# Row norms laid twice, the state space norm by pairs, and later rows in a fused two-block model

## What was changed

Seven things are done. Two columns are laid along the rows twice, over 512 elements, in the four main norms and in each group's state space norm. There VectorE scales 512 elements at once, and the weight `a_nw` moves into the rounding. The memory norm's rows stand one step later in the plan. The products of `w_xo` go in pairs, two to a bank, with one addition and one square for two tiles. The feed forward norm's rows come a turn later, and the first gate product's evacuation with them. In the layer norm TensorE subtracts the mean of pairs 4 and 6 by identity matmuls, VectorE's subtractions of 8 and 14 come between the scalings, and the row scale is laid twice in two banks, one copied to `T1(9)`. After layer norm 0 three products of `kv_w` go together instead of two.

```diff
+    def ln(self, layer):
+        self.step("ln", layer, "stat")
+        self.step("ln", layer, "sub", 4)
+        self.step("ln", layer, "rows")
+        self.step("ln", layer, "more")
+        self.step("ln", layer, "sub", 6)
+
+    def three(self, keys, name, src, evac):
...
+        for k0 in (0, CK):
+            self.chunks += [(name, m, k0, k0 + CK, 1) for m in range(3)]
+        self.used += 6
+        self.pump(first + 3)
+        self.ln(0)
+        self.pump(first + 4)
+        for j in range(2):
+            self.step("ln", 0, "pair", j)
+        for k1 in range(0, 16, 4):
+            for n, key in enumerate(keys):
+                i = first + 3 * (k1 // CK) + n
+                self.step("half", key, i, k1, k1 + 4, k1 // CK * CK, k1 % CK > 0)
+                if k1 % CK:
+                    self.pump(i + 5)
+                if k1 < 8:
+                    self.step("ln", 0, "pair", 2 + k1 // 4 * 3 + n)
+                if k1 == 12:
+                    self.evac(key, self.products[key])
+                self.slot()
...
     def pair(self, name, m, src, kt):
         i = self.use((name, m, 0, kt, 2))
+        bank, prior = self.big % 3, self.bigs[-3]
         for j in range(2):
             key = ("xo", m + j)
-            p = self.products[key] = dict(name=name, m=m + j, src=src, kt=kt, evac="res", at=j * kt)
-            self.number(key, p)
+            self.products[key] = dict(name=name, m=m + j, src=src, kt=kt, evac="pair", at=j * kt, bank=bank, prior=prior, col=j * S)
             self.step("half", key, i, 0, kt, 0, j == 1)
-            self.evac(key, p)
+        self.bigs.append(key)
+        self.big += 1
+        self.step("two", m)
+        self.low_parts()
+        self.lows += [("xlow", 2, m), ("xlow", 2, m + 1)]
         self.slot()
...
-    q.begin(("mem",), ["tok", "ms", "rows", "rb"], 2, 26)
+    q.begin(("mem",), ["tok", "ms", None, "rows", "rb"], 2, 26)
...
-    q.norm(2)
+    q.norm(2, 2)
...
+            if m == 0:
+                q.held_back = []
             q.product(("fg", m), "w_gate", m, 2, 16, "conv", K=3, cw="ffn_cw", ci=m)
+            if m == 0:
+                q.held_back = None
+                q.step("evac", ("fg", 0))
+                q.evacs.append((("fg", 0), ["convA", "gateA", "cB"]))
...
+        def rows_twice(to, columns):
+
+            rows(to[:, 0:S], columns, 2)
+            return rows(to[:, S:2 * S], columns, 2)
...
-                rows(to, SM(9), 2).then_inc(*pe_norm.up("rows", v))
+                rows_twice(to, SM(9)).then_inc(*pe_norm.up("rows", v))
...
-                rows(to, SM(19), 2).then_inc(*pe_ssm.up("nr", g))
+                rows_twice(to, SM(19)).then_inc(*pe_ssm.up("nr", g))
...
+            elif name == "sub":
+                to = free(("ln", layer, name, m, "c"))
+                w.wait_ge(*dve_ln.of("mu", layer))
+                for j in range(2):
+                    mm(to[:, half(j)], ident, XT[:, m + j, :], start=True, stop=False)
+                    last = mm(to[:, half(j)], ident, T1(7), start=False, stop=True)
...
+        def two(m):                                     # VectorE
+            w.wait_ge(*pe_prod.of(("xo", m + 1)))
...
+            pair = XT[:, m:m + 2, :]
+            dve.tensor_tensor(pair, pair, h2(banks[plan.products["xo", m]["bank"]][:, :]), ALU.add).then_inc(
+                *dve_ev.up(("xo", m + 1)))
...
-                for i in range(4):
-                    y = T2(YY[i // 2])[:, half(i % 2)]
-                    dve.scalar_tensor_tensor(y, y, pc("a_nw", 4 * g + i), from_bank("nr")[:, 0:S], ALU.mult,
-                                             ALU.mult).then_inc(
+                for hq in range(2):
+                    y = T2(YY[hq])
+                    dve.tensor_tensor(y, y, from_bank("nr")[:, :], ALU.mult).then_inc(
...
-                for m in (2, 6, 8, 12, 14):
-                    centred(m)
+                centred(2)
...
+                rstd = bank("ln", layer, "rows", "r")[:, 0:S]
+                if j > 1:
+                    w.wait_ge(*act_ln.of("more", layer))
+                    rstd = T1(9)
...
+        def two(m):                                     # GpSimd
...
+            square = T2(9 + m // 2 % 2)
+            if m == 0:
+                pool.tensor_copy(T2(8), square).then_inc(*pool_acc.up(2, 0))
+            else:
+                w.wait_ge(*pool_acc.of(2, m - 2))
+                pool.tensor_tensor(T2(8), T2(8), square, add).then_inc(*pool_acc.up(2, m))
```

More of the change, by code:

```diff
@@ L180, in __init__ @@
         self.last_of = {}
-        self.lowed = set()
     def give_bank(self, label, keep=False):
@@ L190, in step @@
     def step(self, kind, *what):
-        for b in BANKS.get((kind, what[-1] if what else None), ()):
+        for b in BANKS.get((kind, what[1] if kind == "ln" else what[-1] if what else None), ()):
             self.give_bank((kind, *what, b))
@@ L300, in low_parts @@
         self.lows = []
-    def two(self, keys, name, ms, src, evac):
-        for key, m in zip(keys, ms):
+    def ln(self, layer):
[5 more added lines that the diff above has]
+    def three(self, keys, name, src, evac):
+        for m, key in enumerate(keys):
             self.products[key] = dict(name=name, m=m, src=src, kt=16, evac=evac, at=0)
@@ L306, in two @@
             self.number(key, self.products[key])
+        first = self.used
         for k0 in (0, CK):
[L308 to L314, removed]
+            self.chunks += [(name, m, k0, k0 + CK, 1) for m in range(3)]
@@ L329, in project @@
         self.low_parts()
-    def low_now(self):
-        self.step("low", self.split - 1)
-        self.lowed.add(self.split - 1)
     def norm(self, v, gap=1, first=2):
         self.begin(("norm", v), ["sums", "rows"], gap, first)
-VERSION = {("wo", 1): 1, ("xo",): 2, ("dn", 3): 3}
+VERSION = {("wo", 1): 1, ("dn", 3): 3}
 LAYER = {("so", 3): 0, ("bo", 1): 1}
@@ L392, in make_plan @@
     q.begin(("mem",), [tile[k] for k in range(6, 14)] + [("L", 13)], 3)
-    q.begin(("mem",), ["tok", "ms", "rows", "rb"], 2, 26)
+    q.begin(("mem",), ["tok", "ms", None, "rows", "rb"], 2, 26)
     q.project("wo", "w_out", list(range(8, 16)), 8, part=1)
-    q.drain()
+    q.drain(1)
     for what in ("B", 14), ("B", 15), ("L", 14), ("L", 15):
@@ L451, in make_plan @@
             q.drain()
[L452 to L456, removed]
+    q.three([("bkv", m) for m in range(3)], "kv_w", 4, "bkv")
     q.begin(("mid", 1), [("x", m) for m in range(16)] + [None] * 12 + ["s"], 1, 1)
-    for m in (2, 3):
-        q.product(("bkv", m), "kv_w", m, 4, 16, "bkv")
+    q.product(("bkv", 3), "kv_w", 3, 4, 16, "bkv")
     q.drain(1)
@@ L468, in make_plan @@
     q.project("bo", "b_w_out", list(range(8, 16)), 8, part=1)
-    q.step("ln", 1, "stat")
-    q.step("ln", 1, "apply")
+    q.ln(1)
+    for j in range(8):
+        q.step("ln", 1, "pair", j)
     q.step("finish")
@@ L628, in program @@
     SPLIT_G = {0: "mix_g", 1: "xattn_g", 2: "ffn_g", 3: "final_g"}
-    SQUARE_ON = {0: "A", 1: "G", 2: "A", 3: "G"}
+    SQUARE_ON = {0: "A", 1: "G", 3: "G"}
     def version(key):
@@ L733, in half_of @@
             p = plan.products[key]
-            ps = banks[p["bank"]][:, 0:S]
+            col = p["col"] if "col" in p else 0
+            ps = banks[p["bank"]][:, col:col + S]
             slot = i % HL
@@ L788, in norm @@
                 w.wait_ge(*ld_con.of("con"))
-                if v:
+                if v == 2:
+                    w.wait_ge(*pool_acc.of(2, 12))
+                    w.wait_ge(*act_sq.of(2, 14))
+                elif v:
                     w.wait_ge(*pool_acc.of(v, 14))
@@ L793, in norm @@
                     w.wait_ge(*dve_norm.of("squares"))
-                first, last = (ACC[:, :], T1(9)) if v else (T2(11)[:, 0:S], T2(11)[:, S:2 * S])
+                parts = (ACC[:, :], T1(9)) if v else (T2(11)[:, 0:S], T2(11)[:, S:2 * S])
+                if v == 2:
+                    parts = [T2(i)[:, half(j)] for i in (8, 11) for j in range(2)]
                 for c in range(2):
-                    mm(to[:, c:c + 1], first[:, quarter(c)], ones[:, 0:1], start=True, stop=False)
-                    m = mm(to[:, c:c + 1], last[:, quarter(c)], ones[:, 0:1], start=False, stop=True)
+                    for i, part in enumerate(parts):
+                        m = mm(to[:, c:c + 1], part[:, quarter(c)], ones[:, 0:1], start=(i == 0), stop=(i == len(parts) - 1))
                 m.then_inc(*pe_norm.up("sums", v))
@@ L1119, in mid, with ln @@
                     *pe_ln.up("mid", layer))
-        def ln(layer, name):
+        def ln(layer, name, m=None):
             if name == "stat":
@@ L1138, in ln @@
                 m.then_inc(*pe_ln.up("cols", layer))
-            else:
+            elif name == "sub":
[4 more added lines that the diff above has]
+                    last = mm(to[:, half(j)], ident, T1(7), start=False, stop=True)
+                last.then_inc(*pe_ln.up("sub", layer, m))
+            elif name in ("rows", "more"):
```

(118 more changed lines are left out.)

## The computation

```python
# first block
x = x + hybrid_mixer(rmsnorm(x, mix_norm_g), ...)        # gated delta rule and block attention
x = x + cross_attention(x, rmsnorm(mem, mem_norm_g), ...) # w_xkv, w_xq, w_xo
x = x + conv_ffn(rmsnorm(x, ffn_norm_g), ...)             # w_gate, w_up, w_down
x = rmsnorm(x, final_norm_g)
# second block, layer 0: a state space mixer; layer 1: windowed attention
yg = y.reshape(bsz, seqlen, SSM_GROUPS, D_INNER // SSM_GROUPS)
yg = yg * rsqrt(mean(square(yg), -1) + EPS_2)
y = yg.reshape(bsz, seqlen, D_INNER) * norm_w             # then @ w_out
x = _layernorm(ALPHA * x + h, ln_g[layer], ln_b[layer])   # after each layer
k, v = shared_kv(x, kv_w, kv_b)                           # ahead of layer 1
```

## The kernel as it stood

| what | value |
|---|---|
| time, median of 2 runs | 2479.43 us (2479.02 to 2479.84) |
| the profiled execution's own time, and its span | 2481.32 us, 2479.5 us |
| TensorE busy | 2425.2 us, 98% |
| VectorE, ScalarE, GpSimd busy | 1736.7, 1221.8, 429.0 us |
| chain that ended last | TensorE 91%, VectorE 4%, GpSimd 2% |
| 490 to 560 us (end of `w_out`, start of `w_xkv`) | TensorE busy 66.71 of 70.00 |
| 635 to 665 us (`w_xo`) | TensorE busy 27.21 of 30.00 |
| 1420 to 2040 us (state space) | TensorE busy 620.00 of 620.00, VectorE 477.39 |
| 2100 to 2125 us (layer norm 0) | TensorE busy 16.63 of 25.00, clock 0.73 |
| 2455 to 2479.5 us (layer norm 1, end) | TensorE busy 9.29 of 24.50 |

### Profiler output for the unedited kernel

The page is one execution under the profiler, slowest core; times in us unless marked ns, Lnnn a source line. Parts: engine busy times, 40 slices in busy tenths (PEclk is TensorE's granted clock), DMA queues, the critical chain, the costliest instruction groups (busy, mean ns, idle before and its releaser), DMA issues.

```text
span 2479.5 us, 51489 instructions
## 1 busy us (share of the span) xinstructions
PE 2425.2 (98%) x20822; PEld 2369.3 (96%) x20822; DVE 1736.7 (70%) x2780; ACT 1221.8 (49%) x1924; POOL 429.0 (17%) x543
## 2 busy tenths in 40 slices
PE   7999999999999999999999999999999999899997
PEld 7999999999899999999999999999999999899997
DVE  6677646685766655656657877777787777777777
ACT  5433334554544444444444555445445554565554
POOL 1233310160200000000003201230101112511002
PEclk9999999999999999999999999999999999899998
DMA  6433335555455556556556554454454445444443
GB/s 222 157 120 120 126 126 181 189 188 164 160 192 193 193 181 211 195 174 211 195 176 193 186 171 161 154 179 162 154 188 160 151 161 178 153 150 142 152 164 118
DMA packets 124503, 418.36 MB, mean 169 GB/s; under 512 B 13796, under 2 KB 17644, under 8 KB 124012
## 3 DMA queue, kind: packets, MB, share of 16 engines
q1 hardware_dynamic: 124268, 415.06, 50.9%
HBM read 412.37 MB, written 3.68 MB: 168 GB/s over the span
## 4 chain that ended last, share of the span: by engine, by line
PE 91%; DVE 4%; issue 2%; POOL 2%; ACT 1%; DMA 0%; SPq 0%; ACTq 0%; DVEq 0%; POOLq 0%
PE b L749 27%; PE b L751 27%; PE b L750 26%; PE b L728 1%; DVE WL L1604 1%; PE b L1087 1%; DVE t1s L1702 1%; PE b L865 1%; PE b L1098 1%; POOL ACC L2322 1%; PE b L878 1%; DVE XT L2205 0%; POOL t1s L2479 0%; PE b L1146 0%; POOL t1s L2347 0%
## 5 line engine op out<-in xcount | busy, mean ns | idle before, releaser
L749 PE MATMUL b<-XH,WH 128*128 128x256 f32 x4224 | 1197.3, 283 | 21.7 <-DVE WL L1604 17.2
L750 PE MATMUL b<-XL,WH 128*128 128x256 f32 x4224 | 1174.1, 278 | 0.0
L751 PE MATMUL b<-XH,WL 128*128 128x256 f32 x4224 | 1174.1, 278 | 0.0
L1207 ACT ACTIVATE WH<-WR 128x1024 fp32r<-128x1024 f32 (+2 forms) x811 | 818.0, 1012 | 535.7 <-PE b L751 530.6
L1604 DVE TENSOR_TENSOR WL<-WR,WH 128x1024 fp32r<-128x1024 f32 (+2 forms) x811 | 987.2, 1227 | 15.5 <-ACT WH L1207 15.2
L749 PEld LDWEIGHTS b<-XH,WH 128*128 128x128 f32 x4224 | 796.9, 189 | 33.8 <-issue 19.1
L750 PEld LDWEIGHTS b<-XL,WH 128*128 128x128 f32 x4224 | 798.2, 189 | 3.0 <-issue 2.4
L751 PEld LDWEIGHTS b<-XH,WL 128*128 128x128 f32 x4224 | 797.5, 189 | 0.0
L749 PE MATMUL b<-OH,WH 128*128 128x256 f32 x1680 | 473.5, 282 | 2.5 <-DVE WL L1604 2.0
L751 PE MATMUL b<-OH,WL 128*128 128x256 f32 x1680 | 467.1, 278 | 0.0
L750 PE MATMUL b<-OL,WH 128*128 128x256 f32 x1680 | 467.0, 278 | 0.0
(11 more groups left out here) (388 smaller groups left out, 2210.0 us busy)
## 6 DMA issues: line engine op xcount, KB each, us to landing
WR<-a_w_in SPq DMA_DIRECT2D x160, 512.0 KB, 3.6
WR<-w_in SPq DMA_DIRECT2D x112, 512.0 KB, 3.6
WR<-w_gate SPq DMA_DIRECT2D x88, 512.0 KB, 4.2
WR<-w_up SPq DMA_DIRECT2D x88, 512.0 KB, 4.2
WR<-a_w_out SPq DMA_DIRECT2D x64, 512.0 KB, 3.4
WR<-b_w_in SPq DMA_DIRECT2D x64, 512.0 KB, 3.6
WR<-w_down SPq DMA_DIRECT2D x64, 384.0 KB, 3.5
WR<-w_down SPq DMA_DIRECT2D x64, 320.0 KB, 2.9
```

Of the source, the lines that this page charges most:

```text
L749: mm(ps, WH[:, slot, at:at + P], xh, start=(k == 0), stop=False)
L750: mm(ps, WH[:, slot, at:at + P], xl, start=False, stop=False)
L751: m = mm(ps, WL[:, slot, at:at + P], xh, start=False, stop=(k == p["kt"] - 1))
L1207: act.activation(WH[:, s, 0:n], WR[:, r, 0:n], ACT.Copy).then_inc(*act_w.up(i))
```

## Measured

The kernel now needs 0.78% more time.

The changed kernel takes 2503.14 us (median of 12 runs, 2476.91 to 2506.09) against 2479.83 us (11 runs, 2479.02 to 2481.01): 1.0078 times the time before, interval 1.0051 to 1.0106 (a ratio of means), so slower, by under 2%. The times fall into two groups that the number cannot be read without: of thirteen executions on record, one of them outside the median, three are at 2474.9, 2476.9 and 2477.6 us, ten, the profiled one among them, at 2502.5 to 2506.1, and none between. The mean granted clock is 0.998 or 0.999 in all of them.

A forecast was written before the change was run, and what follows sets the result against it. The prediction took TensorE's matrix products to bound the kernel, so only waits or half clock could give time back. Its terms, 4.2 + 2.5 + 3.8 - 2, made 8.5 us less: 2471 us, range 2465 to 2477.

The forecast's parts named there:

- the feed forward norm's rows: Feed forward norm: rows coming later give back most of their 1.0 us of the 11.3 us spent on powers.
- The way to the slower side: GpSimd's wide additions and shared banks make output products wait longer and the clock falls there too: about 2483 us.
- The memory norm: Rows one 2.8 us product later, about when GpSimd's power ends: 2.7 us wait plus 1.5 us at half clock, 4.2 back.
- The output products, in pairs: Cross attention output: one addition and one square for two tiles, three pairs in flight, give back about 1.5 of 2.1 us.
- The first layer norm: First product starts about 2 us sooner; identity matmuls fill part of the gap, saving 1.5 of 3 us lost to clock.
- The last norm: The norm at the kernel's end gains 0.3 us.
- The doubled transposes: Two more transposes at eight group norms and four others, 0.11 us each, cost near 2 us.

## Looking back

### Why the prediction was wrong

The forecast was 2471 us, 8.5 us less; measured were 2503 us, 23 more. The step that failed is the one on the feed forward norm's rows, the transposes that lay this norm's factor, a power that GpSimd makes, along the 256 rows within the first gate product. The prediction booked their later place as "most of their 1.0 us" gained, and took the matmuls behind them to run as before.

**The main cause is what it left out.** The prediction took the pace of uninterrupted matmuls, the time from the start of one to that of the next, for fixed, so that only waits, half clock and added work could move the time. But in these traces a stream of 256 column matmuls with a weight load each has one of two paces at full clock, 113.3 or 117.7 ns, and keeps the one it has until something interrupts it. The feed forward stage is one stream of some 6290 matmuls behind those rows. Before, TensorE waited 1.0 us for that power there and went on at 113.3; with the rows a turn later it does not wait and stays at 117.7, and from these rows to the final norm's it takes 746.86 us instead of 720.00, 26.9 more. All other stretches together are 5.2 us shorter.

The late rows put alone into the kernel before took 2505 to 2509 us in ten of ten runs, where the kernel before in the same set had 23 of 31 at 2479 to 2484. With the late rows alone taken out of the changed kernel it took 2477.7 us in the median, seven of ten runs quick. Two transposes added to the changed kernel a third of the way through the stage moved the pace from 117.6 to 113.3 ns there, at 2484.1 us. So it is shown that the pace cost the time and that the late rows brought the slow one. That the lost wait is what matters about the late rows is likely, and not shown: with GpSimd slowed, so that TensorE waits 0.8 us at the late place, eight of ten runs were quick (2478.3 us in the median), but the changed kernel was not run on that chip.

**The way to the slower side** that it named, wide additions that make the output products wait until the clock falls, did not happen: the granted clock is 1.00 from 632.5 to 660.5 us, the stretch of these products.

**The memory norm,** whose 2.7 us wait and the half clock behind it were to give 4.2 us: right. From the last attention head's rows to the next norm's rows the trace has 86.09 us before and 81.87 after; the wait and the half clock are both gone.

**The output products, in pairs, 1.5 us:** mis-sized. From the first of these matmuls to the norm's sums it is 27.9 us before (635.92 to 663.81) and 27.2 after (632.18 to 659.34), 0.7 less: VectorE's weight split still makes TensorE wait, two waits of together 2.1 us where there had been four of together 1.8 and one of 0.6. And the sums now run over four pieces instead of two, 1.7 us instead of 0.8 before the first gate matmul, a cost the sum left out. The wait for the power behind them, 1.0 us, did go, with the loss above as its price.

**The first layer norm, 3.5 us** (2 for an earlier first product, 1.5 of the 3 lost at half clock): the two gains came, and a cost was left out. From the norm's first sum to the first product it is 8.8 us instead of 12.0, and the clock no longer falls. But the tiles behind the first come late: four waits for the rests that GpSimd makes cost 2.6 us. From the first sum of this layer norm to that of the next it is 354.1 us before (2106.5 to 2460.6) and 352.7 after (2131.8 to 2484.5), only 1.4 less.

**The last norm, 0.3 us:** too low, 2.2 us. From its mean to the end it is 17.45 us before and 15.26 after. VectorE starts to scale 4.7 us behind the mean instead of 7.0.

**The doubled transposes, near 2 us against:** about right. Twelve norms with two more of 0.11 us each make 2.6. From the first state space group's rows to the last one's, seven doublings, the stretch grew from 557.5 to 558.1 us, though it had 1.0 us less at the slow pace.

**Net of the pace** the change does help, by less than the 8.5 us forecast: its executions at the quick pace take 2475 to 2478 us where the kernel before beside it takes 2479 to 2481, and those at the slow pace 2502 to 2506 where the kernel before, in other sets of runs, takes 2507 to 2510.

**Open:** what inside TensorE makes the two paces, and what decides at an interruption. At the feed forward norm's rows the quick pace was frequent behind a wait (seven of ten runs with the rows' turn put back, eight of ten with the late wait) and rarer without one (three of thirteen with the whole change, four of ten ahead of the single added break, none of ten with two transposes instead of four, none of ten with the late rows in the kernel before). With twelve added breaks the profiled run was quick from there on without a wait. But a wait is no general rule. Over all eight traces, 41 of the 68 streams of 40 or more matmuls that began behind an idle time of over 0.25 us were quick, and 539 of the 837 others. Where a norm's two or four row transposes came without a wait, a slow stream came out quick 100 times of 152, and a quick one stayed quick 15 times of 16. The kernel before ran quick in 11 of 11 runs beside the changed kernel, in 23 of 31 in a second set and in 5 of 19 in a third, on another chip than the second; why is not known.

### What to carry to other kernels

Count matmuls per microsecond in a stage where TensorE is "100% busy" before and after a change: 4.4 ns in each of some 6290 matmuls made 27 us here, more than any wait in the trace (the longest is 14.6 us). When a long stage is one unbroken stream, its pace is settled at the last interruption ahead of it, so moving that interruption to save a 1 us wait can cost 27, and a break of two transposes costs 0.2 us and can win most of it back. And a kernel with two groups of times needs both groups looked at: the median of the kernel before was 2479.8 us in one set of runs and 2507.7 in another.

### What the runs showed of the hardware that was not expected

Two paces at the full granted clock of 2.4 GHz: 113.3 and 117.7 ns from one 256 column matmul to the next, with a weight load for each (710 us hold 6267 matmuls before and 6031 after). The Trainium skill, "TensorE: Matmul & The Clock Gate", section "Wait — 56ns, not 53.3ns?", has a warm spacing of N / 2.4 GHz and about 2.5 ns more for matmuls back to back; for 256 columns that makes, as an estimate by that page, 109 ns. The trace does not agree exactly: both paces lie above, and the measured ones decide here. Within a stream the pace showed no tie to what the other engines did: through the products, evacuations and transfers of the feed forward stage it stayed as it was, and it changed only at interruptions of TensorE's own stream.
